# Middle's instruction order chosen over 40 kept partial courses, judged by engine clocks

### Which function is being tuned?

```python
def layer_inputs(x, norm_g, w_in, ...):
    h = rmsnorm(x, norm_g) @ w_in
    qa, ka, va, za, qb, kb, vb, zb, ga, gb = jnp.split(h, _split_points(), axis=-1)
    ...

def diff_attention(q, k, v, q_pos, k_pos, lam, slopes):        # branch A, 4 heads
    s = jnp.einsum('bqhcd,bkhcd->bhcqk', q, k) * (DK_A ** -0.5)
    s = s - slopes[...] * dist                                  # ALiBi, block-causal mask
    p = jax.nn.softmax(s, axis=-1)
    a = p[:, :, 0] - lam * p[:, :, 1]
    return jnp.einsum('bhqk,bkhe->bqhe', a, v)

def retention(q, k, v, r):                                      # branch B, 4 heads, recurrent over blocks
    intra = (q @ k.T * d_intra) @ v
    cross = q @ r * xi
    r = decay * r + (k * zeta).T @ v

def layer_output(x, oa, ob, za, zb, ga, gb, ...):
    oa = rmsnorm(oa) * (1.0 - lam_init) * silu(za)
    ob = rmsnorm(ob) * silu(zb)
    m = ga * (oa @ w_oa) + gb * (ob @ w_ob)
    return x + m @ w_out
```

### What does the change do?

`middle` no longer places one filler at a time. For each group of two attention steps it tries several numbers of fillers at three places (`FILLS`), each with and without a gate projection first, on a copy of every partial course that it holds. Courses are ranked by the TensorE time that was neither a filler's nor a value product's (`waste`), and up to 40 are kept, of those with the same count of placed fillers at most three. At the end the course whose TensorE clock is lowest becomes the order. The clocks themselves (`Clocks`) hold other durations than before, the three scratch buffers of exponentials, the bank that each filler needs, a cost for changing between products over 64 and 128 rows, and 9.0 us for the first transposing DMA of the retention's keys. The steps are the same as before, only their order differs, and the two later stages are untouched.

```diff
--- before.py
+++ after.py
@@ -136,13 +136,303 @@
 
 
 FIRST_PIECE = 2
-HOP_US = 0.1
-TURN_US = 0.2
-AHEAD_US = 8.0
-ROOT_US = 3.8
-LATER_US = 1.0
-TURN_DMA_US = 1.5
-TURN_LANDS_US = 2.5
+LATER_US = 0.6
+AHEAD_US = 9.0
+FIRST_TURN_US = 9.0
+KEPT = 40
+FILLS = [(a, b, c) for a in range(4) for b in range(2) for c in range(3) if a + b + c <= 3]
+
+
+class Clocks:
+
+
+    SEM = 0.2
+    ON_PE = {"act": 0.25, "dve": 0.24}
+    PE_US = {"za": 1.73, "rk": 1.73, "rv": 1.73, "rz": 1.73, "rq": 0.875, "rs": 0.224, "ru": 0.224, "ro": 0.455, "sf": 0.0}
+    HALF_US = {"rq": 0.25, "za": 1.06, "rk": 1.06, "rv": 1.06, "rz": 1.06}
+    EXP_US = {3: 0.782, 2: 0.569, 1: 0.36, 4: 1.0}
+    ROOT_US = 3.45
+
+    def __init__(self):
+        self.now = {"pe": 0.0, "act": 0.0, "dve": 0.0, "pool": 0.0, "sp": 0.0}
+        self.made = {}
+        self.by_rows = False
+        self.useful = 0.0
+        self.exps, self.normed, self.gated = (), (), ()
+
...
+    def fill_us(f):
+        if f[1] == 0 and f[0] in Clocks.HALF_US:
+            return Clocks.HALF_US[f[0]]
+        return Clocks.PE_US[f[0]]
+
+    def at(self, *key):
+        return self.made.get(key, 0.0)
+
+    def pe(self, us, by_rows, *inputs):
+        t = max((self.now["pe"],) + inputs)
+        if by_rows != self.by_rows:
+            t += 0.095
+            self.by_rows = by_rows
+        self.now["pe"] = t + us
+        return t + us + 0.1
+
+    def on(self, engine, us, *inputs):
+        t = max(self.now[engine], 0.0, *inputs) + us
+        self.now[engine] = t
+        return t
...
+    def scores(self, *group):
+        done = []
+        for (u, j), pair, _ in group:
+            if u[0] == "p":
+                done.append(self.pe(0.054 * self.blocks(u, j), True, self.at("pair", pair)))
+            else:
+                done.append(self.pe(0.25 if u[1] < 8 else 0.4, True, self.at("pair", pair), self.at("kcT", u[1], j // 2)))
+        for i, ((u, j), pair, _) in enumerate(group):
+            if u[0] == "p" and j >= TILES[u[1]][0]:
+                done[i] = self.pe(0.115, False)
+        for i, ((u, j), pair, _) in enumerate(group):
+            back = self.at("pv", *self.exps[-3]) if len(self.exps) >= 3 else 0.0
+            t = self.on("act", self.EXP_US[self.blocks(u, j)], done[i], back) + self.ON_PE["act"]
+            self.made["exp", u, j] = self.made["pair", pair] = t
+            self.made["scored", u, j] = done[i]
+            self.exps = self.exps[-2:] + ((u, j),)
+
+    def values(self, step, pt, last):
+        u, j = step
+        us = 0.23 if u[0] == "s" else 0.115 * self.blocks(u, j)
+        inputs = [self.at("exp", u, j), self.at("vc", u)]
+        if j == Plan.unit_steps(u)[0]:
+            inputs.append(self.at("sums"))
+        self.made["pv", u, j] = t = self.pe(us, False, *inputs)
+        self.useful += us
+        if last and u[0] == "s" and u[1] < 7:
+            self.made["vc", ("s", u[1] + 1)] = self.on("pool", 1.28, t) + 6.0
+
...
+    def rk(self, b, bk):
+        t = self.pe(self.fill_us(("rk", b)), False, self.at("bank", bk))
+        t = self.on("dve", 0.6, t, self.at("ru_mm", b - 1))
+        self.made["bank", bk] = t + self.ON_PE["dve"]
+        self.made["kbT", b] = self.turn(2.6 if b else FIRST_TURN_US, t + 0.3, self.at("rs_mm", b - 1))
+        if b == 0:
+            self.on("pool", 0.63)
+
...
+    def rs(self, b, bk):
+        t = self.pe(0.224, False, self.at("bank", bk), self.at("kbT", b), self.at("qbT", (b + 1) // 2, 3))
+        self.made["rs_mm", b] = t
+        self.made["bank", bk] = self.made["sd", b] = self.on("dve", 0.6, t, self.at("ro_mm", b - 1)) + self.ON_PE["dve"]
+
+    def ru(self, b, bk):
+        t = self.pe(0.224, False, self.at("bank", bk), self.at("vb", b))
+        self.made["ru_mm", b] = t
+        t = self.on("dve", 0.78, t, self.at("Rb", b) + 0.15)
+        self.made["bank", bk] = t + self.ON_PE["dve"]
+        if b == 0:
+            self.on("dve", 0.6)
+        elif b < 16:
+            self.made["Rb", b + 1] = self.on("pool", 0.63, t + self.SEM, self.at("ro_mm", b - 1))
+
...
+class Course:
...
+    def __init__(self, gates):
+        self.clocks = Clocks()
+        self.tail = None
+        self.gates = gates
+        self.base = self.nfill = 0
+        self.later, self.floats, self.order_a = (), (), ()
+        self.filled = self.stepped = 0.0
+
...
+    def step(self, kind, *args):
+        self.tail = (self.tail, (kind, *args))
+        if kind in Course.TIMED:
+            Course.TIMED[kind](self.clocks, *args)
+
+    def waste(self):
+        return self.clocks.now["pe"] - self.filled - self.clocks.useful
+
...
+    def settle(self):
+        while self.later:
+            item = min(self.later, key=self.ready)
+            if self.ready(item) + LATER_US > max(self.clocks.now["pe"], self.clocks.now["dve"]):
+                return
+            self.emit(item)
...
+    def put(self, f):
+        if f[0] == "sf":
+            self.settle_a()
+            self.order_a += ("sf",)
+            self.step("sf")
+            self.later += (("gated_a", "sf"),)
+            return
+        if f[0] == "ro" and ("gated_b", f[1] - 1) in self.later:
+            self.emit(("gated_b", f[1] - 1))
+        self.step(*f, 6 + self.nfill % 2)
+        self.nfill += 1
+        if f[0] == "rz":
+            self.later += (("gated_b", f[1]),)
+        if f[0] == "za" and not self.gates:
+            self.step("load_gates0")
+        if f in Plan.EARLY_GATE:
+            self.step("load_gate1", Plan.EARLY_GATE.index(f))
+        self.filled += Clocks.fill_us(f)
+
...
+    def put_next(self, base, gate_first, share):
+
+        self.settle()
+        if self.floats and self.clocks.at("sums") + 4.0 < self.clocks.now["pe"]:
+            f = self.floats[0]
+            self.floats = self.floats[1:]
+            self.put(f)
+        if self.gates and (gate_first or self.gates[0][0] <= share or self.base >= len(base)):
+            self.put_gates([self.gates[0][1]])
+        elif self.base < len(base):
+            self.base += 1
+            self.put(base[self.base - 1])
+        else:
+            return False
+        return True
 
 
...
-    def on(self, engine, us, *inputs):
-
-        self.clock[engine] = max(self.clock[engine], *inputs, 0.0) + us
-        return self.clock[engine] + HOP_US
-
-    def estimate(self, kind, *args):
-
...
@@ -359,159 +564,92 @@
                 entered.add(u[1])
                 gates += [(passed / whole, b) for b in TILES[u[1]]]
             passed += self.step_cost(u, j)
-        gates.sort()
-        cost = lambda f: self.PE_US.get(f[0], 0.38) * self.part(f)
-        whole_fill = sum(cost(f) for f in base) + 17 * self.PE_US["za"]
-        self.clock = {"pe": 0.0, "act": 0.0, "dve": 0.0, "pool": 0.0, "sp": 0.0}
-        self.made = {}
-        later, floats, order_a = [], [], []
-        filled = stepped = 0.0
-
-        def step(*s):
-            self.add(*s)
...
-        def put_next(limit):
-
-            settle()
-            share = stepped / whole
-            gate = [("za", gates[0][1])] if gates else []
-            urgent = gate if gate and gates[0][0] <= share + 0.04 else []
-            choices = urgent + floats + base[:1] + gate
-            if not choices:
+        whole_fill = sum(map(Clocks.fill_us, base + [("za", b) for _, b in gates]))
+        groups = [seq[n:n + 2] for n in range(0, len(seq), 2)]
...
+        whole_fill = sum(map(Clocks.fill_us, base + [("za", b) for _, b in gates]))
+        groups = [seq[n:n + 2] for n in range(0, len(seq), 2)]
+        first = Course(tuple(sorted(gates)))
+        first.put_gates(TILES[seq[0][0][1]])
+
+        def score(course, k):
+            course.step("scores", *[(s, (2 * k + i) % 2, (2 * k + i) % 3) for i, s in enumerate(groups[k])])
+
+        score(first, 0)
+        kept = [first]
+        for k, group in enumerate(groups):
+            tried = []
+            for course in kept:
+                for before, between, inside in FILLS:
+                    for gate_first in (False, True):
+                        if gate_first and (before + between + inside == 0 or not course.gates
+                                           or course.gates[0][0] > course.stepped / whole + 0.25):
+                            continue
+                        new = course.copy()
+                        if self.pass_group(new, groups, k, base, (before, between, inside), gate_first, whole, score):
+                            ahead = new.filled - whole_fill * new.stepped / whole
+                            if k <= 3 or k == len(groups) - 1 or -4.0 <= ahead <= AHEAD_US:
+                                tried.append(new)
+            tried.sort(key=Course.waste)
+            kept, like = [], {}
+            for course in tried:
+                key = (course.base, len(course.gates))
+                like[key] = like.get(key, 0) + 1
+                if like[key] <= 3 and len(kept) < KEPT:
+                    kept.append(course)
```

(211 more changed lines are left out.)

79 lines of the change are left out of this document (74 added, 5 removed).

### Where does the old version spend its time?

How to read it: one execution, slowest core, us unless ns; L and a number is a source line. 1 busy time by engine, 2 the same in 40 slices (tenths; PEclk the granted TensorE clock), 3 DMA queues, 4 the chain that set the end, 5 groups by cost and what they waited for, 6 DMA issues and landing times.

```text
span 708.2 us, 16479 instructions; the slowest of 8 cores (701.1 to 708.2 us)
## 1 busy us (share of the span) xinstructions
PE 654.2 (92%) x5110; PEld 368.7 (52%) x5110; DVE 331.4 (47%) x945; ACT 366.9 (52%) x726; POOL 223.1 (32%) x588
## 2 busy tenths in 40 slices
PE   3879999869998998899899988999999999999997
PEld 1344555346565655556555555654444545666643
DVE  2585877414454454545545675564222233322244
ACT  3375666456777766768667776762222201233200
POOL 2064445601433414234322254344322201222210
PEclk9999999998999999999999999999999999999999
DMA  8957997693748647535650425244950089400024
GB/s 167 163 144 200 216 229 177 139 141 58 109 54 86 85 65 90 67 69 65 89 79 16 88 40 74 50 72 100 166 105 0 1 264 263 143 1 1 1 105 148
DMA packets 85335, 73.15 MB, mean 103 GB/s; under 512 B 63297, under 2 KB 65473, under 8 KB 84610
## 3 DMA queue, kind: packets, MB, share of 16 engines
q0 software_dynamic: 23568, 25.33, 26.9%
q1 hardware_dynamic: 61682, 46.77, 26.4%
HBM read 68.77 MB, written 17.83 MB: 122 GB/s over the span
## 4 chain that ended last, share of the span: by engine, by line
PE 72%; ACT 7%; issue 7%; DVE 6%; DMA 4%; POOL 3%; SPq 0%; DVEq 0%; POOLq 0%; ACTq 0%
PE psall L788 13%; PE psall L816 8%; PE psall L1011 8%; PE psall L1035 8%; PE psall L1017 8%; PE psall L1047 8%; PE psall L918 7%; PE psall L878 4%; ACT TMP L1154 3%; PE psall L947 2%; DMA TMP<-TMP 2%; PE psall L860 1%; DMA v_p<-TMP 1%; DVE TMP L1480 1%; PE psall L804 1%
## 5 line engine op out<-in xcount | busy, mean ns | idle before, releaser
L1154 ACT ACTIVATE TMP<-psall,consts 128x768 bf16<-128x768 f32 (+2 forms) x204 | 159.4, 829 | 43.3 <-PE psall L878 24.9
L1542 DVE SCALAR_TENSOR_TENSOR TMP<-TMP,psall 128x512 f32<-128x512 f32 (+2 forms) x80 | 47.3, 594 | 111.3 <-PE psall L1035 58.1
L816 PE MATMUL psall<-WA,XNT 128*128 128x512 bf16 (+1 forms) x432 | 94.0, 385 | 5.2 <-DVE XNT L1286 4.4
L788 PE MATMUL psall<-WB,XNT 128*128 128x512 bf16 (+1 forms) x432 | 96.0, 374 | 0.4 <-DVE TMP L1379 0.3
L1766 POOL TENSOR_TENSOR KVQ<-TMP 128x512 bf16<-128x512 f32 (+2 forms) x40 | 43.5, 1090 | 141.8 <-DVE TMP L1542 141.8
L918 PE MATMUL psall<-KVQ,TMP 128*128 128x129 bf16 x1088 | 82.4, 222 | 6.2 <-DVE TMP L1480 4.7
L1220 ACT ACTIVATE TMP<-psall,consts 128x512 f32<-128x512 f32 (+2 forms) x40 | 24.5, 613 | 116.5 <-PE psall L1011 86.9
L918 PEld LDWEIGHTS psall<-KVQ,TMP 128*128 128x128 bf16 x1088 | 64.9, 99 | 24.7 <-issue 23.3
L816 PEld LDWEIGHTS psall<-WA,XNT 128*128 128x128 bf16 (+1 forms) x432 | 40.1, 104 | 49.6 <-issue 10.3
L878 PE MATMUL psall<-KVQ 64*128 64x384 bf16 (+2 forms) x408 | 53.6, 312 | 8.4 <-ACT TMP L1154 6.7
L788 PEld LDWEIGHTS psall<-WB,XNT 128*128 128x128 bf16 (+1 forms) x432 | 38.6, 101 | 37.4 <-issue 4.2
(11 more groups left out here) (157 smaller groups left out, 990.4 us busy)
## 6 DMA issues: line engine op xcount, KB each, us to landing
OAB<-x_p SPq DMA_DIRECT2D x15, 512.0 KB, 9.2
y_p<-KVQ SPq DMA_DIRECT2D x24, 256.0 KB, 2.7
WB<-w_in POOLq DMA_DIRECT2D x20, 256.0 KB, 8.0
KVQ<-x_p SPq DMA_DIRECT2D x9, 512.0 KB, 5.4
k_p<-TMP SPq DMA_DIRECT2D x16, 256.0 KB, 3.6
v_p<-TMP SPq DMA_DIRECT2D x16, 256.0 KB, 6.4
WA<-ck POOLq DMA_DIRECT2D x8, 512.0 KB, 6.3
WA<-cv POOLq DMA_DIRECT2D x8, 512.0 KB, 8.1
```

The source lines that it names most:

```text
L788: ins = e.matmul(dst, lhsT=XNT[:, kc_, c0:c0 + nt], rhs=Wt[:, kc_, cols], start=(kc_ == 0), stop=(kc_ == 7))
L816: ins = e.matmul(dst, lhsT=XNT[:, c, c0:c0 + nt], rhs=Wt[:, c, cols], start=(c == 0), stop=(c == 7))
L1154: ins = e.activation(out=p[:, 0:768].rearrange("p (c n) -> p c n", c=2)[:, :, c0:nq], in_=two[:, :, c0:nq], func=AF.Exp, bias=btab[:, col: ...
L1542: e.scalar_tensor_tensor(out=u[i][:, 0:n], in0=th[i][:, 0:n], scalar=1.0, in1=banks[4 * half + 2 + m][:, 0:n], op0=ALU.add, op1=ALU.mult). ...
```

### What were the times without the change?

| | us |
|---|---|
| median of 3 runs (708.82 to 709.29) | 708.91 |
| the profiled execution's own time | 709.78 |
| its span, slowest core (701.1 to 708.2 over the 8 cores) | 708.2 |
| busy TensorE (PE) | 654.2 |
| busy ScalarE (ACT) | 366.9 |
| busy VectorE (DVE) | 331.4 |
| busy GpSimd (POOL) | 223.1 |

### What happened to the run time?

The changed kernel took 702.62 us (median of 4 runs, 700.65 to 704.92), beside 709.1 us for the kernel before on the same chip: a ratio of 0.99, with an interval of 0.9878 to 0.9921, so 6.5 us less. The profiled execution took 704.92 us, with a span of 703.4 us on its slowest core; the spans of the eight cores have a mean of 698.1 us, where before they had 704.8 us.

The account below looks back on a forecast made before the run. TensorE was taken to bound the middle and everything behind it. 4.5 + 7.0 + 1.0 - 2.5 = 10.0 us off 708.9 gave 698.9 us, between 691 and 706, with chance 0.83 for faster.

Parts of the forecast that it names:

- That TensorE's idle time in the middle becomes time: Middle: TensorE bounds it and everything behind, so each microsecond of its idle time taken there reaches the end.
- The first `rs` wait: Middle: first `rs` stands 5.0 us until its transposed keys land; fillers put ahead take 4.5 us off.
- The small waits: Middle: waits for exponentials and a unit's sums, 13.1 us together; the search covers a good half, 7.0 us off.
- The clock: Middle, behind a stretch with 3.8 us idle: granted clock 0.92 over 20 us; idle halved gives 1.0 us back.
- New waits: Engines or transfers later than the model has them, with a fixed order letting nothing slip past: 2.5 us lost.
- The rival: Retention steps bunched near the middle's end: small waits 6.5 us up, new 5.0 us wait, 715.9 us; slower had chance 0.10.

### Why was the prediction right in its time, and where its terms were off?

The main cause: the new order takes 6.5 us of TensorE's idle time out of the middle (24.0 to 17.5 us, mean of 8 cores), and with it every stretch of half clock there, which is worth another 2.0 us; 1.8 us of the 8.5 us are lost outside the middle, and the time fell by 6.5 us, from 709.1 to 702.62 us. The largest single piece is the wait of the first block's `rs` for its transposed keys: with that step and the three products ahead of it put back early in the new order, the middle grew by 5.7 us (3.0 us the wait, 2.4 us the half clock behind it) and the kernel took 706.93 us. What the other small waits are worth is read from the sums of waits and not from a run of its own.

- **The time.** The forecast was 698.9 us, between 691 and 706, so 10.0 us off; 702.62 us were measured, 6.5 us off. The side and the range were right, but the gain forecast was half as large again as the one measured. Measured, the terms below are 4.1 us for the waits of `rs`, 2.1 us for the small waits, 0.3 us for other waits, 2.0 us for the clock and 1.8 us against it. One term was far too large and one too small, so part of their errors cancel.
- **That TensorE's idle time in the middle becomes time.** Right in the main. The output stage behind the middle ran without a gap before and after, except for one new wait of 0.8 us at its start.
- **The first `rs` wait, 4.5 us.** Right in kind and nearly in size: the waits of `rs` went from 4.7 to 0.6 us in the mean of the cores, 4.1 us, of which 3.6 us at the first one.
- **The small waits, 7.0 us.** This is the term that was mis-sized. The waits for VectorE, mostly for a unit's sums, fell by 4.5 us, about half as forecast. But those for the exponentials rose by 2.4 us, from 10.0 to 12.4 us, so the sum fell by 2.1 us. The forecast took about half of these waits as gaps that the search covers and did not reckon with others of the same kind opening; its 2.5 us of new waits stood for engines and transfers that come later than the model has them. Of the rise, 1.3 us stands ahead of the first `rs` (0.7 to 2.0 us), where the new order spreads the same six fillers over two more groups, and 1.1 us later in the middle. The number of fillers is fixed, so one that covers a wait for sums is missing in another group; that this is the reason for the later part too is likely, but no run shows it.
- **The clock, 1.0 us.** The kind was right, the size too small and the place only half of it. It was read off the stretch at 300 us alone; behind the first `rs` the slowest core ran at 0.56 and 0.58 for 8 us as well. Middle less its waits fell from 305.3 to 303.3 us, 2.0 us. That this is the clock is shown by the old order with three steps moved by hand (the first block's `rs` and `ru` and the second block's `rk`, two groups later): six of its cores ran the middle at full clock, and there it was 302.6 to 303.4 us. That idle time brings the half clock was shown by filling the wait with 22 products of no use: the clock behind it was then full on all cores. The Trainium skill, "TensorE: Matmul & The Clock Gate", Part 1: The HAM clock gate, tells of a gate that halves the clock of an idle engine and gives it back under load; the trace agrees, with 0.5 to 0.6 behind the long waits and 1.00 in the changed kernel's middle.
- **New waits, 2.5 us against it.** Measured were 1.8 us, of which half belongs to the change. The first merge product waits 0.8 us for the last transposed rows, and the handover grew from 6.9 to 7.8 us. Another 0.9 us in the mean came from one core whose unchanged first stage ended late in the profiled execution, which no order of the middle explains.
- **Where the search stands.** The forecast credited the search with the small waits and the one constant with the first wait, as if they could be had apart. In the old placing that held only in part. With the first transposed keys held to land 9.0 us after issue, and nothing else changed, it took 704.75 us, about half of the gain; with 13.0 us it took 706.89 us, as the first `rs` no longer waited but others did, one for 2.8 us. With the three steps moved by hand in the old order, six cores had a middle 4 us shorter in the profiled execution, and the time did not fall by any amount that can be told (706.6 us), as two cores fell to the half clock elsewhere. And with one course kept in place of 40 the kernel took 729.88 us. Of the orders run, only the one chosen from 40 courses has no wait over 1.3 us in the middle and no half clock there. That the whole gain needs just this is a reading of these runs; no run gave the search the old constant.
- **The rival.** Slower by a bunched retention chain, 715.9 us, did not come with 40 courses. With one course kept the kernel was slower still, and TensorE's waits in the middle were 35.9 us, but not for this reason: the largest were for exponentials, for a unit's sums and for transposed keys of the sample, and none of note for the last block's state.

What stays open: which of the shorter waits decides whether a core keeps its clock. With the three steps moved by hand, two cores that were busy for 2.33 and 2.25 of 4 us ahead went different ways.

### What carries over to other kernels?

When a static order is changed, add up the busiest engine's waits over the whole stage, not only the one that is being closed: opening the wait of the first `rs` again in the new order cost 5.5 of the 7.1 us that the ratios to the kernel before give, while closing it by hand in the old order gained no time that can be told. On eight cores the slowest one counts, so read every core, and in short windows: in the old order with three steps moved by hand, a clock under 0.8 in one and in three windows of 4 us on two cores undid what the other six had gained. Where waits for two engines compete for the same fillers, count the sum of both as the prize, here 2.1 us and not the 4.5 us by which one of them fell.

### What did the hardware show that was not expected?

A wait of 1.6 us with short ones around it, at 294 to 299 us, was followed by 4 us at about 0.6 on four cores of the kernel before and by the full clock on the other four. Behind longer waits the half clock came each time: on all eight cores of the kernel before around the first `rs` wait of 2.9 to 5.4 us, and, with that `rs` put back early in the new order, on the seven cores that waited 2.8 to 4.9 us there and not on the eighth, with 1.7 us. When the first wait was filled with products of no use, five cores had a half clock at 429 us, where the kernel before has waits of 1.2 to 1.6 us at full clock. So whether a core loses its clock at a wait of about 1.5 us differs between cores and between executions; that removing one wait moves the half clock to another is not shown. The changed kernel, with 17.5 us of waits in the middle but none over 1.3 us, had no such stretch on any of its eight cores.
